# Two token tiles summed in PSUM over all rounds, first U products ahead of the last gate store, last normalisation in groups, and TensorE's round loop written out

## The chip, the cores and the metric

The kernel runs on one core of a Trainium2 chip. A core has five engines with instruction streams of their own: TensorE (matmul), VectorE, ScalarE, GpSimd and SyncE (SP); they wait for each other by semaphores. The metric is the device time of one execution in microseconds (us); lower is better.

## What is computed

An encoder layer over 1280 tokens of width 1024 (256 of a prompt, 1024 of a sample), in float32. Its second half, on which the change bears, is a retrieval over 16384 single-neuron experts: each token looks up 128 of them (8 heads, 16 each) and sums their outputs.

```python
s_top, i_top = lax.top_k(sc, PEER_TOPK)
...
best, pos = lax.top_k(cand, PEER_TOPK)
eidx = jnp.take_along_axis(cidx, pos, axis=-1)
g = jax.nn.softmax(best, axis=-1)
act = jax.nn.gelu(jnp.einsum('td,thkd->thk', xc, u[eidx]).astype(jnp.float32))
coef = (g * act).astype(xc.dtype)
return jnp.einsum('thk,thkd->td', coef, v[eidx])
...
x = layer_norm(DEEPNORM_ALPHA * x + peer(...), ln2_g, ln2_b)
```

## The kernel before

The 1280 tokens are ten tiles of 128. The first 1600 us or so hold attention, Fourier mixing and the expert lookups, with the two prompt tiles done altogether. The rest is the mixed part, in which eight tiles are worked off in two ways at once.

Five tiles (5 to 9, `ND` = 5) take the dense way: their gates were spread beforehand into a matrix of all 16384 experts (`spread_gates` in memory, one 128x640 block for each of the 128 columns j). All experts of a column are computed for all 640 tokens. A round is four columns (`ROUND` = 4), so there are 32 rounds (`NR`). In a round TensorE does U products for each column e = 0 to 3 (`activations`, L1333: 48 matmuls of 320 tokens; float32 operands are split in a high and a low part, three products each), into PSUM `twin[0]` and `twin[1]` by turns. ScalarE applies GELU (`hid`), VectorE multiplies by the gates (L1815), ScalarE makes the high half `ah`, VectorE the low half `al` (L1820). Then TensorE sums over the four columns times V (`sums`, L1344: for each of the five tiles 24 matmuls of 512 columns, into `acc[t]`, a pair of banks), and VectorE adds each finished tile from PSUM to `xn` (L1827), five additions a round. `acc` is `twin[2], twin[3], twin[0], twin[1], twin[2]`. The low halves of U and V are VectorE's too (L1575, L1581).

Three tiles (2 to 4) take the sparse way, on engines that the dense one leaves free: GpSimd fetches the U or V row of each looked-up expert (L711) into a ring of 5, later 8 buffers, and VectorE multiplies and reduces it (L1781, `v == 0`) or adds it scaled (L1792). These "slots" (128 a half, six halves, bounded by `HALF_AT`) and 70 pieces of the last two lookups (rounds 0 to 4 and 6 to 11, `PIECES_AT`) are the side items. `DVE_ORDER` writes VectorE's order within a round by hand: a `1` is one side item, `g`, `l`, `u`, `v` the dense steps, `a0` to `a3` additions, `*` all items left, and `p` the addition of the last tile of the round before. Each U column needs its high half (ScalarE, `u_hi`) and low half (`u_lo`) before its products; three buffers (`U_SLOTS`) hold them.

SP issues the loads in one order: U columns (L537), gate blocks (L542), V (L547), held scores of the two late lookups (L552), and before them the stores of the spread gates, 4 MB each (L525). ScalarE's stream waits for `started` (VectorE, after the halves of x) and for both halves of `spread_gates` (`g_out`) before the first `u_hi`. The mixed part ends with a normalisation of the eight tiles: all statistics (L1397, L1398), one square root by ScalarE (L1040), then two passes for each tile (L1407, L1409) and its store.

TensorE's stream runs the rounds in a loop of ten passes of three rounds, and two rounds behind it.

## Time and profile before

| | |
|---|---|
| median of 3 runs | 3473.86 us (3467.19 to 3475.79) |
| profiled execution | 3469.63 us, of which span 3467.4 us |
| TensorE busy | 3012.8 us (87%) |
| VectorE busy | 3007.1 us (87%) |
| ScalarE busy | 964.9 us (28%) |
| GpSimd busy | 1979.5 us (57%) |
| DMA, mean | 276 GB/s |

"Idle before" in a row is the time that the engine stood ahead of the instruction, with what ended it; "issue" is time in which it waited for nothing that the profile shows. Times are from the span's start.

### The profile page before, as it was taken

To read this page: it belongs to the slowest core of one execution; us is meant where nothing else is said; L and a number is where in the kernel's file an instruction comes from. 1 tells how busy PE (TensorE), PEld (TensorE's weight loads), DVE (VectorE), ACT (ScalarE), POOL (GpSimd) and SP (SyncE) were. 2 spreads that over 40 slices of the span, in tenths; PEclk is the share of its full clock that TensorE was granted. 3 is DMA by queue.
4 is the path that set the end of the run, shared out by engine and by line. 5 is a ranking of instruction groups with operands and counts; after the bars stand their busy time and mean duration, and the time that the engine had idled before them with its cause. 6 is when DMAs were issued, how large, how long until landed. Compare 5 with 4: busy or idle time off the path is not lost.

```text
span 3467.4 us, 44758 instructions
## 1 busy us (share of the span) xinstructions
PE 3012.8 (87%) x15342; PEld 2408.0 (69%) x15342; DVE 3007.1 (87%) x5561; ACT 964.9 (28%) x1636; POOL 1979.5 (57%) x1660
## 2 busy tenths in 40 slices
PE   8899995777995047786999899999999999999995
PEld 5464442554485036666899789888989999898985
DVE  5359879997999988787999799989899999989999
ACT  1310010563011038785131222222213122222211
POOL 0005777433657668885544545566566667766662
PEclk9799998999998569998999999999999999999998
DMA  8108999545899806558888878789999999999995
GB/s 277 42 26 286 394 396 402 170 129 215 317 352 409 346 11 138 122 122 267 274 299 281 306 271 315 271 325 326 352 323 357 335 345 350 338 346 326 348 331 197
DMA packets 449490, 956.71 MB, mean 276 GB/s; under 512 B 193648, under 2 KB 220400, under 8 KB 448752
## 3 DMA queue, kind: packets, MB, share of 16 engines
q0 software_dynamic: 184320, 671.17, 53.5%
q1 hardware_dynamic: 264944, 282.56, 24.3%
q8 instruction: 137, 2.24, 0.3%
q14 instruction: 89, 0.73, 0.1%
HBM read 902.24 MB, written 51.38 MB: 275 GB/s over the span
## 4 chain that ended last, share of the span: by engine, by line
PE 36%; DVE 11%; DMA 4%; issue 3%; POOL 1%; ACT 0%; SPq 0%; DVEq 0%; POOLq 0%; ACTq 0%
PE twin L1333 18%; PE twin L1344 18%; DVE peer_sb L1792 1%; DVE xln L1792 1%; POOL big L685 1%; DVE ul_sb L1575 1%; DVE vl_sb L1581 1%; DVE xln L1827 1%; DMA late_sb<-in_pu,idx_sb 1%; DVE gate_sb L1815 1%; DMA xln<-in_pu,idx_sb 1%; DVE xln L1781 1%; DMA spread_gates<-big 1%; DVE late_sb L1781 1%; DVE al_sb L1820 1%
## 5 line engine op out<-in xcount | busy, mean ns | idle before, releaser
L1333 PE MATMUL twin<-xh_sb,uh_sb 128*128 128x320 f32 x2048 | 471.1, 311 | 45.5 <-DVE ul_sb L1575 39.0
L1333 PE MATMUL twin<-xl_sb,uh_sb 128*128 128x320 f32 x2048 | 469.8, 311 | 0.0
L1333 PE MATMUL twin<-xh_sb,ul_sb 128*128 128x320 f32 x2048 | 469.2, 311 | 0.0
L711 POOL DMA_INDIRECT late_sb<-in_pv,idx_sb x212 | 303.7, 1433 | 178.2 <-DVE xln L1792 62.4
L1344 PE MATMUL twin<-vh_sb,ah_sb 128*128 128x512 f32 x1280 | 394.9, 390 | 3.4 <-issue 3.4
L1344 PE MATMUL twin<-vl_sb,ah_sb 128*128 128x512 f32 x1280 | 394.4, 389 | 0.0
L1344 PE MATMUL twin<-vh_sb,al_sb 128*128 128x512 f32 x1280 | 394.2, 389 | 0.0
L711 POOL DMA_INDIRECT late_sb<-in_pu,idx_sb x210 | 293.5, 1398 | 176.0 <-DVE big L1781 116.9
L1333 PEld LDWEIGHTS twin<-xh_sb,uh_sb 128*128 128x128 f32 x2048 | 345.9, 189 | 51.6 <-issue 47.8
L1333 PEld LDWEIGHTS twin<-xh_sb,ul_sb 128*128 128x128 f32 x2048 | 345.3, 189 | 0.0
L1333 PEld LDWEIGHTS twin<-xl_sb,uh_sb 128*128 128x128 f32 x2048 | 345.3, 189 | 0.0
L685 POOL TENSOR_SCALAR big<-small,big 128x128 f32<-128x128 f32 x320 | 284.1, 900 | 66.7 <-ACT big L724 42.0
L724 ACT ACTIVATE gate_sb<-twin 128x640 f32<-128x640 f32 x128 | 89.0, 695 | 795.6 <-PE twin L1333 795.4
L633 POOL DMA_INDIRECT big<-in_pv,idx_sb x184 | 188.2, 1023 | 170.1 <-issue 55.4
L1344 PEld LDWEIGHTS twin<-vl_sb,ah_sb 128*128 128x128 f32 x1280 | 240.2, 188 | 50.4
L1344 PEld LDWEIGHTS twin<-vh_sb,al_sb 128*128 128x128 f32 x1280 | 240.2, 188 | 50.3
L1344 PEld LDWEIGHTS twin<-vh_sb,ah_sb 128*128 128x128 f32 x1280 | 238.4, 188 | 52.7 <-issue 5.6
L1781 DVE CUSTOM_DVE_ANT_0 late_sb<-late_sb,peer_sb 128x1024 f32<-128x1024 f32 x210 | 250.8, 1218 | 16.0 <-DMA late_sb<-in_pu,idx_sb 15.8
L1827 DVE TENSOR_TENSOR xln<-xln,twin 128x1024 f32<-128x1024 f32 x160 | 191.5, 1213 | 47.1 <-PE twin L1344 42.9
L711 POOL DMA_INDIRECT xln<-in_pu,idx_sb x116 | 168.0, 1449 | 106.6 <-DVE big L1781 76.7
L711 POOL DMA_INDIRECT xln<-in_pv,idx_sb x114 | 169.0, 1482 | 104.2 <-DVE peer_sb L1792 40.3
L1302 PE MATMUL twin<-big 128*128 128x128 f32 x1280 | 193.7, 298 | 30.8 <-POOL big L685 22.4
(264 smaller groups left out, 6250.7 us busy)
## 6 DMA issues: line engine op xcount, KB each, us to landing
u_raw<-in_ut SPq DMA_DIRECT2D x128, 512.0 KB, 7.1
v_raw<-in_pv SPq DMA_DIRECT2D x128, 512.0 KB, 9.0
spread_gates<-wbuf SPq DMA_DIRECT2D x5, 4096.0 KB, 20.8
spread_gates<-big SPq DMA_DIRECT2D x5, 4096.0 KB, 20.9
gate_sb<-spread_gates SPq DMA_DIRECT2D x64, 320.0 KB, 6.2
big<-spread_gates SPq DMA_DIRECT2D x64, 320.0 KB, 5.1
wbuf<-in_dft_sample SPq DMA_DIRECT2D x4, 2048.0 KB, 20.4
xln<-in_x SPq DMA_DIRECT2D x10, 512.0 KB, 7.5
```

The costliest lines, as they stand in the source:

```text
L633: pool.indirect_dma_start(row_p(n), None, (pu, pv)[v], bass.IndirectOffsetOnAxis(ap=idx[:, t, c:c + 1], axis=0))\
L685: last = pool.tensor_scalar(hot[:, 0, 4 * (b % 2) + k, :], iota_row, slot_t[:, 0, t:t + 1], slot_t[:, 2, t:t + 1], ALU.is_equal, ALU.mult)
L711: pool.indirect_dma_start(ring[k], None, (pu, pv)[v], bass.IndirectOffsetOnAxis(ap=idx[:, NG_P + g, c:c + 1], axis=0))\
L724: return nc.scalar.activation(dst, src, func, **kw)
L1302: last = nc.tensor.matmul(bank(6 + b % 2)[:, k * P:(k + 1) * P], hot[:, 0, r, :], hot[:, 1, r, :], start=True, stop=True)
L1333: last = nc.tensor.matmul(act_psum[e % 2][:, h, 0:HN], lhs[k_u][:, k, :], rhs[:, k, h * HN:(h + 1) * HN], start=(k == 0 and rhs is xh and ...
L1344: last = nc.tensor.matmul(acc[t][:, 512 * h:512 * h + 512], lhs[:, e, toks], rhs[:, e, 512 * h:512 * h + 512], start=(e == 0 and n == 0), ...
L1575: nc.vector.tensor_tensor(ul_sb[k][:, :], u_raw[k][:, :], uh_sb[k][:, :].bitcast(F32), ALU.subtract)\
L1581: nc.vector.tensor_tensor(vl[:, e, :], vr[:, e, :], vh[:, e, :].bitcast(F32), ALU.subtract)\
L1781: nc.vector.tensor_tensor_reduce(ring[k], ring[k], xcur, 1.0, 0.0, ALU.mult, ALU.add, act[:, c:c + 1]).then_inc(row_used[k], 1)
L1792: nc.vector.scalar_tensor_tensor(out=into, in0=ring[k], scalar=coef[:, c:c + 1], in1=into, op0=ALU.mult, op1=ALU.add).then_inc(row_used[k], 1)
L1827: nc.vector.tensor_tensor(xn[:, NG + t, :], xn[:, NG + t, :], acc[t][:, :], ALU.add).then_inc(y_add, 1)
```

## The change

- `acc` becomes `twin[2], twin[3], twin[1], twin[0], twin[1]`. Tiles 0 and 1 (`WHOLE` = 2) accumulate in PSUM over all 32 rounds (`start` in the first, `stop` in the last) and are added once at the end. The order within a round's sums: tiles 0 and 1 for e = 0 to 2, tiles 2 and 3, tiles 0 and 1 for e = 3, tile 4. Tile 4 waits for tile 2's addition; column 0 of the next round for tile 3's, column 1 for tile 4's.
- SP: the last gate store ahead of held scores and V, `load_u(2)` ahead of the wait for that store; the second load of held scores from the start of round 6 to the end of round 5's list. ScalarE waits for `g_out[1]` only ahead of `load_x(0)`, which moves behind the first GELU.
- The last normalisation runs in six groups (`LAST_PARTS`), the first inside round 31; the last half's side items are spread so that round 31 has half as many as the others.
- TensorE's 32 rounds are written out.

```diff
+WHOLE = 2
+LAST = [*range(NT_P, NG), *(NG + t for t in (2, 3, 0, 1, 4))]
+LAST_PARTS = [(0, 2), (2, 3), (3, 4), (4, 5), (5, 7), (7, 8)]
-             "a0 a1 1 1 a2 1 1 1 a3 *")
+             "n 1 1 m a0 1 1 1 a1 *")
-        gains_s = (wbuf[:, 0:D], wbuf[:, D:2 * D])
+        gains_s = (big[:, 18 * D:19 * D], big[:, 19 * D:20 * D])
-        acc = [twin[2], twin[3], twin[0], twin[1], twin[2]]
+        acc = [twin[2], twin[3], twin[1], twin[0], twin[1]]
-            ends = [total * (r + 1 - mine[0]) // len(mine) - sum(pieces[mine[0]:r + 1]) for r in mine]
+            share = [2 if r < NR - 1 else 1 for r in mine]
+            ends = [total * sum(share[:r + 1 - mine[0]]) // sum(share) - sum(pieces[mine[0]:r + 1]) for r in mine]
...
             load_u(1)
+            store_gates(ND - 1, 1)
             sp.wait_ge(held_out, 16 * NH)
             load_held(0)
             for e in range(ROUND):
                 load_v(0, e)
-            store_gates(ND - 1, 1)
+            sp.wait_ge(started, 1)
+            load_u(2)
             sp.wait_ge(g_out[1], 16 * (ND + 1))
             for c in range(2):
                 load_gates(c)
-            sp.wait_ge(started, 1)
-            load_u(2)
...
-                for n in range(1, NH):
-                    if q == HELD_AT[n]:
-                        load_held(n)
                 for k in range(ROUND):
...
+                for n in range(1, NH):
+                    if q == HELD_AT[n] - 1:
+                        load_held(n)
...
                 gelu(0)
+                if q == 0:
+                    act_e.wait_ge(g_out[1], 16 * (ND + 1))
+                    load_x(0)
...
-            for m in range(2):
-                act_e.wait_ge(g_out[m], 16 * (ND + 1))
             for c in range(3):
                 u_hi(c)
-                if c == 0:
-                    load_x(0)
...
                 if e < 2:
-                    pe.wait_ge(y_add, q * ND + (e + 3))
+                    pe.wait_ge(y_add, q * NA + (ND - 1 + e))
...
-                pe.wait_ge(y_add, q * ND + ND)
-                for t in range(2):
+                for t in range(WHOLE):
                     for e in range(ROUND - 1):
                         if t == 0:
                             ready(e)
                         part(t, e)
-                ready(ROUND - 1)
-                for t in range(2):
-                    part(t, ROUND - 1).then_inc(y_mm, 1)
-                for t in range(2, ND):
-                    if t < 4:
-                        pe.wait_ge(hid_done, q * ROUND + (t + 3))
-                    else:
-                        pe.wait_ge(y_add, q * ND + (ND + 1))
+                pe.wait_ge(hid_done, q * ROUND + (ROUND + 2))
+                for t in range(WHOLE, ND - 1):
                     for e in range(ROUND):
+                        if t == WHOLE and e == ROUND - 1:
+                            ready(e)
                         last = part(t, e)
                     last.then_inc(y_mm, 1)
+                for t in range(WHOLE):
+                    last = part(t, ROUND - 1)
+                    if final:
+                        last.then_inc(y_mm, 1)
+                pe.wait_ge(y_add, q * NA + (ND + 1))
                 for e in range(ROUND):
+                    last = part(ND - 1, e)
+                last.then_inc(y_mm, 1)
...
-            with pe.Fori(0, NR // U_SLOTS) as i:
-                for j in range(U_SLOTS):
-                    peer_round(i * U_SLOTS + j, j)
-            for j in range(NR % U_SLOTS):
-                peer_round(NR - NR % U_SLOTS + j, j)
+            peer_round(0, 0, first=True)
+            for q in range(1, NR - 1):
+                peer_round(q, q)
+            peer_round(NR - 1, NR - 1, final=True)
...
+            def last_part(n):
+                a, b = LAST_PARTS[n]
+                own = slice(NT_P + a, NT_P + b)
+                for p in range(a, b):
+                    t = LAST[p]
...
+                    for j in range(2):
+                        link(nc.vector.bn_stats(stats[:, t, 6 * j:6 * j + 6], xn[:, t, 512 * j:512 * j + 512]))
+                    link(nc.vector.bn_aggr(mv[:, NT_P + p, :], stats[:, t, :]))
+                nc.vector.tensor_scalar(veps[:, own], mv[:, own, 1], EPS, None, ALU.add).then_inc(var_done, 1)
...
+            for n in range(1, len(LAST_PARTS)):
+                last_part(n)
+                last_rows(n)
```

## Rows read from the trace of the kernel before

**Rows 1.** The chain of waits, by time: start us, us, what.

```profile
1616.06 30.54 PE twin L1333 x192
...
1673.82 28.16 PE twin L1333 x192
...
1958.04 17.73 DMA look_sb<-held_scores
...
2335.53 9.73 PE twin L1333 x48
...
2372.49 28.16 PE twin L1333 x192
2400.65 27.23 PE twin L1344 x120
...
3374.87 28.16 PE twin L1333 x192
```

**Rows 2.** TensorE's timeline: start us, us, line, tiles, shapes, count, [idle before].

```profile
1920.18 0.53 PE L1333 MATMUL twin<-xh_sb,uh_sb 128*128 128x320 f32 x2 [3.59 <-DVE ul_sb L1575]
...
1988.26 0.87 PE L1333 MATMUL twin<-xh_sb,uh_sb 128*128 128x320 f32 x2 [9.49 <-DVE ul_sb L1575]
...
2335.53 0.87 PE L1333 MATMUL twin<-xh_sb,uh_sb 128*128 128x320 f32 x2 [6.29 <-DVE ul_sb L1575]
...
2985.11 0.56 PE L1333 MATMUL twin<-xh_sb,uh_sb 128*128 128x320 f32 x2 [0.97 <-issue]
```

**Rows 3.** VectorE's waits, 1740 to 2400: us, times, longest.

```profile
DVE look_sb L1599 <- DMA look_sb<-held_scores: 10.9, 1, 10.9
```

**Rows 4.** Timeline of SP's queue at the start of the mixed part.

```profile
1583.02 0.83 SPq L537 DMA_DIRECT2D u_raw<-in_ut  x2
...
1584.37 1.90 SPq L547 DMA_DIRECT2D v_raw<-in_pv  x4
1591.82 0.40 SPq L525 DMA_DIRECT2D spread_gates<-big  x1
...
1614.26 11.58 SPq L537 DMA_DIRECT2D u_raw<-in_ut  x2
```

**Rows 5.** Timeline of VectorE there.

```profile
1599.45 3.10 DVE L1764 TENSOR_SCALAR xln<-xln 128x1024 f32<-128x1024 f32 x5
...
1622.88 1.22 DVE L1781 CUSTOM_DVE_ANT_0 peer_sb<-peer_sb 128x1024 f32<-128x1024 f32 x1
...
1636.13 1.22 DVE L1575 TENSOR_TENSOR ul_sb<-u_raw,uh_sb 128x1024 fp32r<-128x1024 f32 x1
```

**Rows 6.** Timeline of ScalarE there.

```profile
1620.64 1.06 ACT L724 ACTIVATE uh_sb<-u_raw 128x1024 fp32r<-128x1024 f32 x1 [4.14 <-DMA u_raw<-in_ut]
1621.72 1.28 ACT L724 ACT_TABLE_LOAD   x1
1625.51 0.71 ACT L724 ACTIVATE gate_sb<-twin 128x640 f32<-128x640 f32 x1 [2.51 <-PE twin L1333]
```

**Rows 7.** Landing times: of the gate stores (L525), and issues of 1583 to 1600.

```profile
DMA to landing us min/median/max: 20.7/20.9/21.6
...
v_raw<-in_pv SPq DMA_DIRECT2D x4, 512.0 KB, 9.8
```

**Rows 8.** Timeline of VectorE around the start of round 12.

```profile
2295.82 2.35 DVE L1827 TENSOR_TENSOR xln<-xln,twin 128x1024 f32<-128x1024 f32 x2
...
2318.20 1.30 DVE L1781 CUSTOM_DVE_ANT_0 peer_sb<-peer_sb 128x1024 f32<-128x1024 f32 x1 [4.95 <-DMA peer_sb<-in_pu,idx_sb]
```

**Rows 9.** Timeline of VectorE at the end.

```profile
3428.63 1.42 DVE L1397 BATCH_NORM_STATS2 small<-xln 128x6 f32<-128x512 f32 x2
...
3443.48 0.17 DVE L1401 TENSOR_SCALAR small<-small 128x8 f32<-128x8 f32 x1
...
3444.17 1.28 DVE L1407 SCALAR_TENSOR_TENSOR xln<-xln,small,wbuf 128x1024 f32<-128x1024 f32 x1
...
3463.10 1.28 DVE L1409 SCALAR_TENSOR_TENSOR xln<-xln,small,wbuf 128x1024 f32<-128x1024 f32 x1
```

More of the change, by code:

```diff
@@ L405, in build @@
             spent[k] += 1
+        NA = ND - WHOLE
         def place_of(t):
@@ L579, in _ @@
                         load_gates(q * ROUND + k + 2)
-            sp.wait_ge(h_mm, NK - 1)
+                for n in range(1, NH):
+                    if q == HELD_AT[n] - 1:
+                        load_held(n)
+            sp.wait_ge(h_mm, NK - 2)
             for rows, v in zip(gains_s, (ln2_g, ln2_b)):
                 sp.dma_start(rows, v.partition_broadcast(P)).then_inc(gain_in[2], 16)
-            for t in range(NT_P, NT):
-                sp.wait_ge(y_done, t + 1)
+            for n, t in enumerate(LAST):
+                sp.wait_ge(y_done, NT_P + n + 1)
                 sp.dma_start(out[t * P:(t + 1) * P, :], xn[:, t, :]).then_inc(y_out, 16)
@@ L1030, in _ @@
             act_e.wait_ge(started, 1)
[L1031 to L1032 removed]
             for c in range(3):
                 u_hi(c)
[L1035 to L1036 removed]
             for q in range(NR):
                 peer_round(q)
[L1039 to L1040 removed]
+            for n, (a, b) in enumerate(LAST_PARTS):
+                act_e.wait_ge(var_done, 6 + n)
+                nc.scalar.activation(std[:, NT_P + a:NT_P + b], veps[:, NT_P + a:NT_P + b], ACT.Sqrt).then_inc(std_done, 1)
         @block.tensor
@@ L1336, in activations, with sums @@
                 last.then_inc(h_mm, 1)
-            def sums(q):
+            def sums(q, first, final):
                 def part(t, e):
                     toks = slice(t * P, (t + 1) * P)
+                    begins = e == 0 and (t >= WHOLE or first)
+                    ends = e == ROUND - 1 and (t >= WHOLE or final)
                     for n, (lhs, rhs) in enumerate(((ah, vh), (ah, vl), (al, vh))):
@@ L1345, in part @@
                                 acc[t][:, 512 * h:512 * h + 512], lhs[:, e, toks],
-                                rhs[:, e, 512 * h:512 * h + 512], start=(e == 0 and n == 0),
-                                stop=(e == ROUND - 1 and n == 2))
+                                rhs[:, e, 512 * h:512 * h + 512], start=(begins and n == 0), stop=(ends and n == 2))
                     return last
@@ L1821, in lo_part, with add, add_whole @@
                     .then_inc(al_done, 1)
-            def add(q, t):
-                dve.wait_ge(y_mm, q * ND + t + 1)
-                dve.wait_ge(y_add, q * ND + t + 1)
+            def add(q, k):
+                t = WHOLE + k
+                dve.wait_ge(y_mm, q * NA + k + 1 + (WHOLE if q == NR - 1 and t == ND - 1 else 0))
+                dve.wait_ge(y_add, q * NA + ND + k)
                 nc.vector.tensor_tensor(xn[:, NG + t, :], xn[:, NG + t, :], acc[t][:, :], ALU.add).then_inc(y_add, 1)
+            def add_whole(t):
+                dve.wait_ge(y_mm, (NR - 1) * NA + NA - 1 + t + 1)
+                nc.vector.tensor_tensor(xn[:, NG + t, :], xn[:, NG + t, :], acc[t][:, :], ALU.add)\
+                    .then_inc(wholes, 1)
+                dve.wait_ge(wholes, t + 1)
             looks = []
@@ L1864, in peer_round @@
                         add(q, int(what[1]))
+                    elif what == "n":
+                        if q == NR - 1:
+                            last_part(0)
+                    elif what == "m":
+                        if q == NR - 1:
+                            last_rows(0)
                     else:
```

50 lines of the change are left out of this document (31 added, 19 removed).

## Prediction

> **What bounds the kernel now.** I read the page first: its shares (table above) show TensorE and VectorE equally busy, so no average decides. The chain of waits in order of time then splits the part the change touches into rounds [rows 1]: from 1616.06 to about 3430 us there are 32 rounds, each of 192 matmuls of U products and 120 matmuls of sums. A round that waits for nothing takes 28.16 + 27.23 = 55.38 us (starts at 2372.49 and, with its sums from 2400.65, the next at 2427.87). 32 of those would be 1772 us; the stretch lasts 1814. The missing 42 us are what the change can win inside the rounds. From 3430 on VectorE alone works until the end.
>
> TensorE's timeline shows where the 42 us are [rows 2]: three long waits for a low half of U (3.59, 9.49, 6.29 us, in rounds 5, 6 and 12), each followed by U products that start slowly, and short gaps of 0.3 to 1.6 us put down to "issue" at starts of every third round (the one of 2985.11 is an example; eight in all, 6.5 us). Those eight stand exactly where the loop over three rounds jumps back. VectorE, not TensorE, makes the three long waits: its waits in rounds 2 to 12 are led by 10.9 us for one load of held scores [rows 3].
>
> **The change, part by part.** I sum against the profiled execution (3469.63 us, span 3467.4), which lies 4.2 us under the median 3473.86 and inside the runs' spread.
>
> *Start of round 0.* Before, the order on SP's queue was: U columns 0 and 1, held scores, four V loads, all at 1583 to 1586, then the last 4 MB store of gates at 1591.82, and U column 2 after `started` and the store's landing, at 1614.26 [rows 4]. TensorE began at 1616.06. Now ScalarE no longer waits for that store before it splits column 0. VectorE finishes its five scalings at 1602.55 [rows 5], then makes the low half (1.2 us), so TensorE begins near 1604, 12 us sooner. It can do columns 0 and 1 (until about 1620). Column 2 is the question. The store is now issued ahead of the held scores, the V loads and column 2: 1.0 + 2.0 + 0.5 MB queue behind 4 MB. That one queue keeps order is what a row shows: held scores issued at 1958.04 behind four V loads needed 17.73 us [rows 1]. The store needs 20.9 us from issue to landing in the median [rows 7], so it lands near 1612.7. Before, the same bytes plus one more half megabyte (two U columns, held scores, V: 4.0 MB) took some 12 us, from 1583.02 to the last V load, issued at about 1586 with 9.8 us to landing in the median [rows 4, 7]; so column 2 lands at 1621 to 1623 if it has the engines alone, and near 1625 as the expert rows, which begin to arrive at 1617, share them. I take 1624.8, as in this kernel U loads and rows run together all the time.
>
> Then ScalarE, in order: column 2's high half 1.06, table load 1.28, the GELU 0.71, x for the expert rows 1.04 (a copy like column 2's) = 4.1 us [rows 6]. VectorE's own round 0 waits for that last one: it starts at 1628.9, against 1622.88 before [rows 5]. From there VectorE needed 14.5 us until the low half of column 3 stood (1622.88 to 1637.35) [rows 5], now 1643.4. TensorE does column 3 in 7.04 us from 1643.5, after 6 us of idleness; after the 6.29 us wait of round 12 the 48 products took 9.7 us instead of 7.04 [rows 1, 2], a quarter of 28.16, so 2 to 2.6 us more. The sums of round 0 start at 1652.6 instead of 1646.6: **+6 us** (bounds: +1 with column 2 at 1621, +8 with it at 1626.5). The 12 us gained by the first products are thus idleness again.
>
> The Trainium skill, page "DMA: Bandwidth & Descriptors", section "Queues, rings and completion order", says that a DMA engine takes the descriptors of one queue in ring order and alternates between queues. The 17.73 us row agrees with the first half. If the rule did not hold here, column 2 would land some 6 us after its issue at 1599.5 and the start would gain about 12 us instead of losing 6; by the alternation it is 1625 rather than 1621.
>
> *Joined sums.* Tiles 0 and 1 stay in PSUM for all rounds, so VectorE adds three tiles a round instead of five: 2 x 1.14 us less of its roughly 52 to 56 us of work. The rest of the sums is the same 120 matmuls, in another order. Rounds 1 to 12 had 34.1 us beyond the free 55.38 each [rows 1]; without the three long waits (19.4 us and their slow restarts) and the jumps some 6 us are left, spread over rounds 7 to 11, about 1.2 us each: less 2.3, VectorE is under TensorE's pace. Two windows become narrower. Tile 4 now sits in the bank pair of tile 2, so its sums (21.8 us after the sums begin, 49.96 us into the round) wait for tile 2's addition, whose sums end 13.6 us in. In round 11 VectorE came to its pair of additions at 2295.82, 45.2 us into the round [rows 8], among the latest of them; now two side items (2.3 us) stand ahead of it, so it would end at 48.7, 1.3 us early. And column 1 of the next round waits for tile 4's addition: window 7.04 us, work 1.3. Both at nothing; if that cover goes, a microsecond costs a microsecond and a slow restart.
>
> *The long waits.* Round 6: the second load of held scores moves from the start of round 6 to about 31 us into round 5, 31 us sooner; even at 17.73 us it lands in time. Its 10.9 us are more than the 9.49 us of TensorE's wait, so that goes, with its slow restart. Round 5 has 27 expert rows in a ring of five and no lookups; VectorE comes to it 1 us sooner with its ring full, which takes the 3.59 us to about 1.2. Round 12: the first row of the new tile can only be fetched when the last row of the old one is used and VectorE stood 4.95 us for it until 2318.20, 10.3 us into the round [rows 8]. VectorE now finishes that last row some 4.5 us before the round instead of about 2 after it, which takes 6.5 us from a wait of 6.29 [rows 2]. I leave 3 us for what remains in rounds 1 to 12 (bounds 0 and 12: nothing, or rounds 5 and 12 as before plus a little). Those rounds lasted 698.7 us (1673.82 to 2372.49), 12 free ones are 664.6 [rows 1]: 34.1 - 3 = **-31 us**.
>
> *The loop.* Between the starts at 2372.49 and 3374.87 there are 18 rounds, 1002.4 us against 996.8 free [rows 1]: all of the **-5.5 us** is at five jumps. Written out, nothing jumps; instruction traffic stays as it is, since the loop's body was read anew in every pass. Bounds: 0 and -5.5. (The jumps of rounds 6, 9 and 12 are in the 31 already.)
>
> *The end.* Before: round 31 starts at 3374.87, the span ends 92.55 us later. Its tail is VectorE's: eight statistics (1.70 each), one square root round (0.69, 3443.48 to 3444.17), eight rows at 2.52, then 3.0 for the last store [rows 9]. Now two tiles are done inside round 31, which also has 15 side items instead of 26 (the last half is split 28, 28, 29, 28, 15; in those other rounds VectorE has 3 more and had some 2 to 4 us of waiting or slack behind its work). Tile 3's sums end at 3422.1 on the old clock; addition 3423.4; merge 1.2; then single-tile groups of 1.70 + 0.69 + 2.52 = 4.9: three end at 3439.4; the group of two with two additions 2.5 + 3.4 + 0.69 + 5.04 = 11.6, 3451.0; last addition and group 6.2, 3457.2; store, 3460.3. That is 85.4 us after the round's start: **-7.1 us** (-5 to -8).
>
> **Sum:** +6.0 - 31.1 - 5.5 - 7.1 = -37.7 us: 3431.9 against the profiled execution, 3436.2 against the median; I forecast the middle, **3434 us**. Its own bounds: best +1 - 34 - 5.5 - 8 = -46.5, 3424; worst +8 - 22 - 0 - 5 = -19, 3453 (all four at once; 3447 with two).
>
> **Rivals.** (a) *The start pays in full.* If column 2 is there when column 1 ends, the sums begin some 12 us sooner than before, not 6 later: 18 less, 3416 us. For it: the store's last quarter might overlap the loads; against it, the row of 17.73 us. 10%. (b) *Rows, not additions, bound rounds 1 to 12.* Round 12's 4.95 us for a row [rows 8] shows such a wait; a VectorE with fewer additions just waits longer, rounds 5 and 12 keep their waits and slow restarts (5 + 9 us): 3448 us. 15%. (c) *Slower: the pinched bank pair.* If VectorE reaches tile 2's addition later than 48.6 us into a round, TensorE stalls before tile 4 in each round. It decides the sign at 37.7 / 31 = 1.2 us a round; at 2 us a round (VectorE at 50.6 in every round, against 41 to 45 plus 2.3) it would be 62 - 38, 3496 us. 3%. (d) *The change doesn't do what it says:* gaps at every third round stay although no jump is left, because the blocks of instructions come late in themselves: 3439 us. Against it, all eight gaps stand at jumps. 7%. The forecast has 65%.
>
> The page "Runtime: NRT & Kernel Launch" of the Trainium skill, section "Instruction fetch mechanics", says that a taken branch breaks the sequential reading ahead; the gap ahead of 2985.11 [rows 2], at such a jump, agrees.
>
> **Range and chances.** 3422 to 3450: it holds the forecast's bounds but the extreme corner, (b) and (d), and leaves out (a) and (c). Faster by over 0.3% (10 us, what a measurement of this kernel can tell) 93%, within 0.3% 4%, slower 3%.
>
> **What the new profile would show.** TensorE starts near 1604 and stands still twice between 1620 and 1644; sums of round 0 from about 1652; no "issue" gap at rounds 15, 18, 21, 24, 27; no wait of VectorE for held scores; three additions a round, VectorE waiting for TensorE ahead of them; 85 us from the last round's start to the end. The forecast is wrong if column 2 lands before 1620, or if TensorE waits for the addition's line ahead of sums.

## The result and the profile after

| | before | after |
|---|---|---|
| median | 3474.41 us (3463.66 to 3481.72, 17 runs) | 3462.42 us (3452.87 to 3469.13, 17 runs) |
| ratio, 95% interval | | 0.9966 (0.9958 to 0.9974) |
| profiled execution | 3469.63 us | 3466.46 us |

Faster by 12 us, a third of the 38 that the forecast summed. The page after, its span, its shares and its costliest group (line, tiles, shape, count, busy and mean of one, idle before them):

```profile
span 3464.7 us, 44354 instructions
PE 3012.1 (87%) x15308; PEld 2417.6 (70%) x15342; DVE 2939.9 (85%) x5509; ACT 966.7 (28%) x1641; POOL 1963.2 (57%) x1660
L1341 PE MATMUL twin<-xh_sb,uh_sb 128*128 128x320 f32 x2048 | 472.4, 312 | 43.7 <-DVE ul_sb L1586 16.0
```

TensorE's work is unchanged, VectorE's is 67 us less (3007.1 before). TensorE is still idle 43.7 us ahead of U products: the places of the idleness moved.

To find them, the span is cut by events: the issue of the last gate store on SP's queue (but for the order of SP's loads the code ahead of it is the same in all kernels here, yet it came between 1588 and 1601 us in the profiled executions, so each is read from that issue on), the starts of rounds, and the span's end.

| us | before | after | change | forecast |
|---|---|---|---|---|
| ahead of the store's issue | 1591.82 | 1600.76 | +8.9 | 0 |
| store's issue to round 1 | 81.8 | 91.8 | +10.0 | +6.0 |
| rounds 1 to 12 (free: 664.6) | 698.7 | 678.7 | -20.0 | -31.1 |
| rounds 13 to 30 (free: 996.8) | 1002.4 | 1007.0 | +4.6 | -5.5 |
| round 31 to the end | 92.7 | 86.4 | -6.3 | -7.1 |

Without the first line, which changes from run to run, the stages give -11.7 us; the medians differ by 12.0. SP's queue after, at the start (start us, duration us, line, tiles, count), against [rows 4]:

```profile
1591.69 0.83 SPq L545 DMA_DIRECT2D u_raw<-in_ut  x2
1600.76 0.40 SPq L533 DMA_DIRECT2D spread_gates<-big  x1
1601.20 18.70 SPq L560 DMA_DIRECT2D look_sb<-held_scores  x1
1619.94 2.76 SPq L555 DMA_DIRECT2D v_raw<-in_pv  x4
1622.74 0.68 SPq L545 DMA_DIRECT2D u_raw<-in_ut  x1
```

The issue of held scores alone holds SP for 18.70 us; column 2 is not even issued until 22.0 us after the store. Their landing (KB each, us from issue to landing, issues of 1600 to 1630):

```profile
look_sb<-held_scores SPq DMA_DIRECT2D x1, 1024.0 KB, 24.8
```

The chain of waits there, and then the timelines of TensorE, ScalarE and VectorE (idle time and its releaser in brackets):

```profile
1622.74 14.61 DMA u_raw<-in_ut
...
1656.01 9.48 PE twin L1341 x48
1665.49 4.56 PE twin L1354 x20
```

```profile
1612.83 0.87 PE L1341 MATMUL twin<-xh_sb,uh_sb 128*128 128x320 f32 x2 [7.46 <-issue]
...
1640.59 0.87 PE L1341 MATMUL twin<-xh_sb,uh_sb 128*128 128x320 f32 x2 [11.78 <-ACT gate_sb L732]
1656.01 0.87 PE L1341 MATMUL twin<-xh_sb,uh_sb 128*128 128x320 f32 x2 [6.69 <-DVE ul_sb L1586]
...
1994.15 0.53 PE L1341 MATMUL twin<-xh_sb,uh_sb 128*128 128x320 f32 x2 [3.42 <-DVE ul_sb L1586]
...
2334.26 0.88 PE L1341 MATMUL twin<-xh_sb,uh_sb 128*128 128x320 f32 x2 [4.31 <-DVE ul_sb L1586]
...
2560.25 0.53 PE L1341 MATMUL twin<-xh_sb,uh_sb 128*128 128x320 f32 x2 [1.58 <-DVE ul_sb L1586]
...
2617.60 0.53 PE L1341 MATMUL twin<-xh_sb,uh_sb 128*128 128x320 f32 x2 [1.74 <-issue]
```

```profile
1637.38 1.06 ACT L732 ACTIVATE uh_sb<-u_raw 128x1024 fp32r<-128x1024 f32 x1 [27.05 <-DMA u_raw<-in_ut]
```

```profile
1641.43 1.23 DVE L1792 CUSTOM_DVE_ANT_0 peer_sb<-peer_sb 128x1024 f32<-128x1024 f32 x1 [1.74 <-ACT peer_sb L732]
```

Column 2 lands 36.6 us after the store's issue. From round 1 on no gap stands at a round's start. All of TensorE's waits there begin some 21 us into a round, ahead of column 3, for VectorE's low half of it: rounds 6 (3.42), 11 (1.51), 12 (4.31), 16, 17 and 28 to 31 (0.55 to 2.03, 8.5 together with 16 and 17). In rounds 13 to 30 of before there was none. Some of these rows name "issue" as what ended the wait; the low half of column 3 is what the stream waits for at that place.

A wait also costs more than it lasts. Before the wait of 4.31 us in round 12 TensorE ran at full clock; around its end the granted clock fell to half (the 1.2 GHz level) for 6.8 us, which this table of two stretches shows (busy time of the engines, granted clock, DMA share, GB/s):

```profile
2333.30:2340.10 6.80, 5.84 (x22) 5.87 (x23) 6.80 (x9) 3.23 (x4) 4.81 (x4) 0.50 1.03 408
2340.10:2372.00 31.90, 31.90 (x154) 27.21 (x153) 26.49 (x39) 5.15 (x6) 20.34 (x14) 1.00 0.91 321
```

This is the "slow restart" of the prediction. VectorE's waits from 2370 to 3370 us (what for, us in total, times, longest), first before, then after:

```profile
DVE xln L1827 <- PE twin L1344: 36.9, 18, 4.2
...
DVE late_sb L1781 <- DMA late_sb<-in_pu,idx_sb: 5.8, 7, 1.3
DVE peer_sb L1792 <- DMA late_sb<-in_pv,idx_sb: 3.3, 5, 1.2
```

```profile
DVE xln L1839 <- PE twin L1354: 61.9, 16, 6.9
...
DVE late_sb L1792 <- DMA late_sb<-in_pu,idx_sb: 10.1, 11, 1.5
DVE xln L1803 <- DMA late_sb<-in_pv,idx_sb: 7.7, 7, 2.6
DVE peer_sb L1803 <- DMA late_sb<-in_pv,idx_sb: 5.7, 8, 1.3
```

The table by windows for 2652 to 3233 us (busy time of the engines, clock, DMA share, GB/s) says how full the DMA engines are (their share was 0.94 in the same window of before, too):

```profile
2652.00:3233.00 581.00, 580.45 (x3302) 533.28 (x3301) 514.72 (x600) 143.14 (x172) 396.99 (x270) 1.00 0.94 345
```

VectorE has more time: it stands 62 us for TensorE's last sum instead of 37. Yet over all its groups it stands 36 us for expert rows instead of 17, and those waits all lie in the first 21 us of a round, where column 3's low half has no slack. The end, against [rows 9], is as forecast: single groups of 4.84 us, from statistics to statistics:

```profile
3434.21 1.41 DVE L1914 BATCH_NORM_STATS2 small<-xln 128x6 f32<-128x512 f32 x2
...
3439.04 1.41 DVE L1914 BATCH_NORM_STATS2 small<-xln 128x6 f32<-128x512 f32 x2
...
3460.35 1.28 DVE L1929 SCALAR_TENSOR_TENSOR xln<-xln,small,big 128x1024 f32<-128x1024 f32 x1
```

### The profile page after: what moved, and what is told of

Read it like the earlier page. It is cut to its first block, busy times and chain, and to the rows that moved or that the text cites. A ratio compares the mean times of both kernels' runs of the same rounds, so it can differ in the third digit from the quotient of the medians.

```text
span 3464.7 us, 44354 instructions
## 1 busy us (share of the span) xinstructions
PE 3012.1 (87%) x15308; PEld 2417.6 (70%) x15342; DVE 2939.9 (85%) x5509; ACT 966.7 (28%) x1641; POOL 1963.2 (57%) x1660
## 4 chain that ended last, share of the span: by engine, by line
PE 44%; DVE 4%; DMA 3%; issue 2%; POOL 2%; SPq 1%; ACT 0%; DVEq 0%; POOLq 0%; ACTq 0%
PE twin L1354 23%; PE twin L1341 21%; POOL big L693 1%; DMA late_sb<-in_pu,idx_sb 1%; SPq L560 1%; DMA xln<-in_pu,idx_sb 1%; DMA late_sb<-in_pv,idx_sb 0%; DVE peer_sb L1803 0%; DMA u_raw<-in_ut 0%; DVE ul_sb L1586 0%; DVE xln L1803 0%; DMA xln<-in_pv,idx_sb 0%; DVE vl_sb L1592 0%; DMA peer_sb<-in_pv,idx_sb 0%; DVE small L1914 0%
## 5 line engine op out<-in xcount | busy, mean ns | idle before, releaser
L1341 PE MATMUL twin<-xh_sb,uh_sb 128*128 128x320 f32 x2048 | 472.4, 312 | 43.7 <-DVE ul_sb L1586 16.0
L719 POOL DMA_INDIRECT late_sb<-in_pu,idx_sb x210 | 303.4, 1445 | 169.4 <-DVE big L1792 110.9
L719 POOL DMA_INDIRECT late_sb<-in_pv,idx_sb x212 | 294.3, 1388 | 164.6 <-issue 58.0
L719 POOL DMA_INDIRECT xln<-in_pu,idx_sb x116 | 158.9, 1370 | 102.5 <-DVE big L1792 74.5
L732 ACT ACTIVATE big<-twin 128x512 f32<-128x512 f32 (+1 forms) x226 | 126.5, 589 | 316.6 <-PE twin L1088 112.8
```

What stands on the lines that cost most here:

```text
L719: pool.indirect_dma_start(ring[k], None, (pu, pv)[v], bass.IndirectOffsetOnAxis(ap=idx[:, NG_P + g, c:c + 1], axis=0))\
L732: return nc.scalar.activation(dst, src, func, **kw)
L1341: last = nc.tensor.matmul(act_psum[e % 2][:, h, 0:HN], lhs[k_u][:, k, :], rhs[:, k, h * HN:(h + 1) * HN], start=(k == 0 and rhs is xh and ...
```

## The experiments

Kernels named a_ are edits of the changed kernel, b_ of the one before. Ratios are to the kernel before on the same chip. Stage times (us) are worked out as in the table above, each from one profiled execution. Their sums and the ratios agree within 7 us (a_late_add: within 9), and rounds 13 to 30 took 1007.0, 1012.9 and 1010.8 us in three kernels with the same code there (after, a_order, a_order_u2): a difference of a few us in one stage is not shown by one row.

| | ratio (95%) | store to round 1 | 1 to 12 | 13 to 30 | end |
|---|---|---|---|---|---|
| before | 1 | 81.8 | 698.7 | 1002.4 | 92.7 |
| after | 0.9966 (0.9958 to 0.9974) | 91.8 | 678.7 | 1007.0 | 86.4 |
| a_order | 0.9936 (0.9923 to 0.9950) | 81.0 | 675.3 | 1012.9 | 86.4 |
| a_order_u2 | 0.9933 (0.9916 to 0.9950) | 81.4 | 676.0 | 1010.8 | 86.5 |
| a_loop | 0.9994 (0.9982 to 1.0006) | 89.6 | 684.2 | 1013.0 | 88.6 |
| b_written | 0.9979 (0.9970 to 0.9988) | 81.0 | 695.0 | 998.5 | 94.0 |
| b_held | 0.9991 (0.9979 to 1.0003) | 82.0 | 692.9 | 1006.7 | 93.5 |
| a_unjoined | 1.0005 (0.9993 to 1.0016) | 91.4 | 687.1 | 1010.9 | 88.0 |
| a_even | 0.9966 (0.9955 to 0.9977) | 90.4 | 674.8 | 1002.1 | 93.6 |
| a_tune | 0.9955 (0.9937 to 0.9972) | 88.8 | 682.7 | 1007.6 | 87.3 |
| a_less_gates | 0.9938 (0.9917 to 0.9959) | 91.2 | 676.1 | 1005.2 | 86.8 |
| a_fewer_rows | 0.9920 (0.9893 to 0.9946) | 91.5 | 676.4 | 996.8 | 85.1 |
| a_v_split | 0.9917 (0.9902 to 0.9933) | 91.3 | 679.2 | 996.8 | 85.1 |
| b_v_split | 0.9992 (0.9981 to 1.0004) | 81.8 | 689.7 | 1005.7 | 92.7 |
| a_unjoined_v_split | 0.9969 (0.9959 to 0.9979) | 91.4 | 690.0 | 998.3 | 89.4 |
| a_order_v_split | 0.9915 (0.9902 to 0.9928) | 80.8 | 679.2 | 996.8 | 85.1 |
| a_late_add | 1.0012 (0.9998 to 1.0027) | 90.7 | 689.6 | 1018.6 | 89.4 |

**The store's place in SP's queue (a_order).**

```diff
             load_u(1)
-            store_gates(ND - 1, 1)
...
                 load_v(0, e)
+            store_gates(ND - 1, 1)
```

> The changed kernel with one step of SP's queue put back: held scores and V ahead of the last gate store, as before; U column 2 still ahead of the wait for that store, ScalarE still free to start early. Theory Q (column 2 is late only because it stands behind 3 MB of loads that stand behind the store, and because the queue takes no further transfers while the store's are in it): column 2 lands within 3 us of the store, VectorE's round 0 starts 28 to 30 us after the store's issue (40.7 in the changed kernel, 31.1 before), the first sums start about 52 us after it (64.6, 54.6): 10 to 13 us faster than the changed kernel. Rival: the expert rows or the gates are what is late; then it gains under 3 us.

The median is 3454.37 us (before 3474.61). From the store's issue to round 1 it took 80.95 us, 10.8 less than after. SP's queue:

```profile
1590.67 0.43 SPq L560 DMA_DIRECT2D look_sb<-held_scores  x1
1591.14 2.03 SPq L555 DMA_DIRECT2D v_raw<-in_pv  x4
1597.71 0.40 SPq L533 DMA_DIRECT2D spread_gates<-big  x1
1605.28 13.55 SPq L545 DMA_DIRECT2D u_raw<-in_ut  x1
```

The whole loss at the start was the store ahead of the held scores and V: this kernel starts as the one before does (81.8), no sooner. The long issue goes to whatever stands first behind the store: now column 2's, 13.55 us.

**Column 2 ahead of the store too (a_order_u2).** The diff is against a_order.

```diff
             load_u(1)
+            load_u(2)
...
-            sp.wait_ge(started, 1)
-            load_u(2)
```

> The changed kernel with held scores and V ahead of the last gate store, as before, and U column 2 ahead of them too: its raw buffer is free long before the rounds. Theory Q: nothing that round 0 needs stands behind the 4 MB store but the gates and the expert rows. TensorE does columns 0, 1 and 2 without a wait; VectorE's round 0 starts some 24 us after the store's issue (40.7 in the changed kernel, 30.7 with column 2 right behind the store, 31.1 before), the first sums start 46 to 48 us after it (64.6, 53.7, 54.6): 5 to 8 us faster than the version with column 2 behind the store, some 3447 us.

Median 3451.0 us; round 1 comes at 81.4 instead of 81.0 us after the store: nothing more, where 5 to 8 us were expected. Column 2 is there early, but TensorE stands 9.28 us ahead of column 3, released by VectorE, as in a_order (9.47). The profile shows what VectorE stands for: the first expert row. First GpSimd, then VectorE:

```profile
1615.88 0.35 POOL L610 IOTA look_sb<- 128x128 bf16 x1 [23.58 <-DMA spread_gates<-big]
1616.80 1.07 POOL L718 DMA_INDIRECT peer_sb<-in_pu,idx_sb  x1 [0.57 <-issue]
```

```profile
1624.20 1.23 DVE L1791 CUSTOM_DVE_ANT_0 peer_sb<-peer_sb 128x1024 f32<-128x1024 f32 x1 [15.78 <-DMA peer_sb<-in_pu,idx_sb]
```

GpSimd's stream, in all kernels here, waits for both halves of `spread_gates` (`pool.wait_ge(g_out[m], ...)`) before it fetches the first row. So that row is fetched 22.5 us after the store's issue (1616.80 against 1594.29), and VectorE's round 0 starts 29.9 us after it, against 31.1 before and 30.7 in a_order. As long as that wait stands, the order of SP's other loads can hardly make it start sooner; what an earlier fetch of the rows would bring was not tried.

**The loop, back in the changed kernel (a_loop), and alone out of the one before (b_written).**

```diff
-            for q in range(1, NR - 1):
-                peer_round(q, q)
+            with pe.Fori(0, (NR - 2) // U_SLOTS) as i:
+                for j in range(U_SLOTS):
+                    peer_round(i * U_SLOTS + (j + 1), j + 1)
```

```diff
-            with pe.Fori(0, NR // U_SLOTS) as i:
-                for j in range(U_SLOTS):
-                    peer_round(i * U_SLOTS + j, j)
-            for j in range(NR % U_SLOTS):
-                peer_round(NR - NR % U_SLOTS + j, j)
+            for q in range(NR):
+                peer_round(q, q)
```

> The changed kernel with TensorE's rounds 1 to 30 in a loop of ten passes of three; rounds 0 and 31 stand outside. Theory L (each jump back costs TensorE 0.4 to 1.6 us where nothing else is waited for): gaps put down to issue at starts of rounds 4, 7, 10 and on, nine in all; 4 to 9 us slower than the changed kernel. Rival M (a gap at a round's start only takes the place of a wait for column 3's low half 21 us later, as VectorE is the later one): under 2 us slower.

> The kernel before with TensorE's 32 rounds written out and nothing else changed. Theory L (a jump back costs by itself; the changed kernel with its rounds in a loop again lost 9 us): the gaps at starts of rounds 6, 9, 12 and on, 6.6 us plus 0.2 each, are gone: 5 to 9 us faster. Rival M (VectorE is late 21 us later in the round anyway): the gaps reappear as waits for column 3's low half: under 2 us faster.

a_loop: 3471.89 us, slower than after by the ratios 0.9994 and 0.9966, some 10 us, a little over theory L. Its gaps stand at rounds 4, 7, 10, ..., 28, one for each jump, 13.1 us together:

```profile
1854.31 0.56 PE L1341 MATMUL twin<-xh_sb,uh_sb 128*128 128x320 f32 x2 [0.93 <-issue]
...
3214.75 0.56 PE L1341 MATMUL twin<-xh_sb,uh_sb 128*128 128x320 f32 x2 [2.56 <-issue]
```

The profile puts five of the nine down to an addition of VectorE, as it does the one of round 27 in the kernel before (1.57 us). That is tile 4's, for which column 0 does not wait: in round 19 of a_loop tile 3's addition was done at 2701.0, the last sum at 2705.6, and the products began at 2707.27.

b_written: 3468.52 us (before 3476.12), 7 us faster, no gap at a round's start, and no wait for column 3 in rounds 13 to 30. That part of the change does what was forecast.

**The second load of held scores alone (b_held).**

```diff
-                for n in range(1, NH):
-                    if q == HELD_AT[n]:
-                        load_held(n)
                 for k in range(ROUND):
...
+                for n in range(1, NH):
+                    if q == HELD_AT[n] - 1:
+                        load_held(n)
```

> The kernel before with the second load of held scores at the end of round 5's list of SP and nothing else changed. My forecast's step: VectorE's 10.9 us wait in round 6 and TensorE's 9.5 us with its slow restart go, 9 to 12 us faster. Rival C (the turn to the coefficients at the start of round 6 makes VectorE late in any case, as in the changed kernel, where TensorE still waited 3.4 us in round 6): 5 to 8 us faster.

Median 3472.54 us (before 3476.12), some 3 us faster, which the interval (0.9979 to 1.0003) does not tell from nothing, and less than either expectation. VectorE's 10.9 us wait [rows 3] is gone, but TensorE's wait in round 6 only fell from 9.49 [rows 2] to 6.28:

```profile
1984.79 0.87 PE L1333 MATMUL twin<-xh_sb,uh_sb 128*128 128x320 f32 x2 [6.28 <-DVE ul_sb L1575]
```

In round 6 VectorE waits 6.7 us for rows ahead of that low half (4.3 in after), and its waits from 1740 to 2400 us are now led by rows:

```profile
DVE xln L1781 <- DMA xln<-in_pu,idx_sb: 10.8, 9, 3.7
DVE late_sb L1781 <- DMA late_sb<-in_pu,idx_sb: 8.7, 6, 4.1
```

**Five additions a round again (a_unjoined).** The accumulators, the waits and `sums` as before, all else of the change kept:

```diff
-        acc = [twin[2], twin[3], twin[1], twin[0], twin[1]]
+        acc = [twin[2], twin[3], twin[0], twin[1], twin[2]]
...
-              "n 1 1 m a0 1 1 1 a1 *")
+              "a0 a1 n 1 1 m a2 1 1 1 a3 *")
```

> The changed kernel with the sums as before: five additions a round, old banks, old order within the sums; start, held load, grouped normalisation and written-out rounds stay. Theory J (VectorE's 2.3 us a round are what made rounds 1 to 12 faster): 8 us slower or more than the changed kernel, most of it in rounds 7 to 12. Theory O (what stalls TensorE is VectorE's fixed order in the first 21 us of a round, ten side items ahead of column 3's low half, and the additions saved come after that, where VectorE now waits for TensorE instead, 80.7 us in all against 40.5): under 5 us slower.

Median 3475.36 us (before 3476.12): without the joined sums nothing is left of the gain. By the stages they are worth 8.4 us in rounds 1 to 12 and 1.6 at the end; the 3.9 in rounds 13 to 30 are no more than kernels with the same code differ by. TensorE waits for column 3 in rounds 28 to 31 here too (1.36 to 3.88 us), but not in rounds 16 and 17.

**The last half's items spread evenly (a_even), and two items fewer ahead of column 3 (a_tune).**

```diff
-            share = [2 if r < NR - 1 else 1 for r in mine]
+            share = [1 for r in mine]
```

```diff
-DVE_ORDER = ("p 1 1 1 1 1 1 g0 1 l0 1 1 1 u3
+DVE_ORDER = ("p 1 1 1 1 1 g0 1 l0 1 1 u3
```

> The changed kernel with the last half's side items split evenly again (25 or 26 a round instead of 28, 28, 29, 28, 15). Theory R (the rows of the side items arrive too slowly for 28 of them in a round, so VectorE is late with column 3's low half in rounds 28 to 31): the waits of TensorE in rounds 28 to 31, 5.2 us and their slow restarts (7.7 us in all), go; the last round gets 11 more items, 13 us of VectorE work, of which it waited for 7.8 us already, so the end grows by 5 to 9 us. Net 0 to -3 us. Rival S (these waits are the rounds' own, whatever the split): they stay, and the kernel is 5 to 9 us slower.

> The changed kernel with two of the ten side items ahead of column 3's low half moved to the end of the round's order (two ones less before u3, taken up by the star). Theory O (the order within a round, not the sum of VectorE's work nor the arrival of rows as such): TensorE's waits for column 3's low half in rounds 6, 11, 16, 17 and 28 to 31 go, those of rounds 0 and 12 shrink by 2.4 us: 10 to 16 us faster than the changed kernel. Rival R (rows arrive too slowly for a round's items wherever they stand): VectorE is as late at the next round's start, under 4 us faster.

a_even: 3463.76 us, no difference; rounds 27 to 30 gain 4.2 us and the end loses 7.2, so the three extra items a round were not free. a_tune: 3460.15 us, by the ratio 0.0011 (4 us) under after, with intervals that overlap: theory O, 10 to 16 us, falls. Its waits only move: in round 6 TensorE now stands 6.58 us at column 1, for tile 4's addition, instead of 3.42 at column 3.

**What makes the rows late (a_less_gates, a_fewer_rows, a_v_split).**

```diff
-                sp.dma_start(g_in_two[c % 2], gates[c]).then_inc(g_in[c % 2], 16)
+                n = TD if c < 2 else P
+                sp.dma_start(g_in_two[c % 2][:, 0:n], gates[c][:, 0:n]).then_inc(g_in[c % 2], 16)
```

```diff
+                if n >= PHASE_2 + 2 * RING and n % 5 == 4:
+                    pool.dma_start(ring[k][:, 0:64], (pu, pv)[v][0:P, 0:64]).then_inc(row_in[k], 16)
+                    continue
```

```diff
-                for e in range(ROUND):
-                    if q:
-                        load_v(q, e)
+                if q:
+                    load_v(q, 0)
                 for k in range(ROUND):
                     if q * ROUND + k + 3 < NK:
                         load_u(q * ROUND + k + 3)
+                    if q and k == 0:
+                        for e in range(1, ROUND):
+                            load_v(q, e)
```

> The changed kernel whose gate blocks after the first two are loaded for 128 of 640 tokens only, the rest stays from before; the output is not the layer's. It takes 1.0 of some 19 MB a round off the DMA engines and changes nothing for TensorE, ScalarE, VectorE. Theory B (DMA throughput bounds the rows): the waits of TensorE for column 3's low half in rounds 6, 11, 12, 16, 17 and 28 to 31 shrink by more than half, some 8 to 15 us less. Rival A (a row's own latency and the ring of 5 or 8 buffers bound them) or rival W (VectorE's work does): the waits stay, under 4 us.

> The changed kernel in which every fifth expert row from round 12 on is not fetched: a small transfer of 64 columns from fixed rows stands in its place, VectorE does the same work on what the buffer holds; the output is not the layer's. Theory R (supply of rows: bytes, descriptors and the wait for a free buffer together make VectorE late with column 3's low half): in rounds 13 to 31 TensorE's waits for it (rounds 16, 17, 28 to 31 in the changed kernel, 12 us with slow restarts) go altogether, VectorE's waits for rows fall by more than half. Rival W (VectorE's own work ahead of that point, 28 items in the last rounds): the waits in rounds 28 to 31 stay at over 5 us. Rounds 0 to 12 stay as they are either way.

> The changed kernel with three of the four V loads of a round moved on SP's queue behind the load of U column 3. Now four V loads (2 MB) leave at a round's start, just when VectorE begins ten side items and column 3 is about to be loaded. Theory V (this burst makes rows and column 3 late): TensorE's waits for column 3's low half in rounds 11, 16, 17, 28 to 31 shrink by more than half; 6 to 12 us faster than the changed kernel. Rival (rows are late at any time, or ScalarE now waits for V): within 3 us, or slower with waits ahead of the sums.

a_less_gates leaves out four fifths of each gate block after the first two: 3454.72 us, but the waits of rounds 16, 17 and 26 to 31 stay (0.57 to 1.61 us; only round 29 has none), so theory B falls. By the ratios it is some 10 us under after, by the stages 5, from two executions and with intervals that touch; where that comes from is open. a_fewer_rows leaves out a fifth of the expert rows: 3448.02, and rounds 13 to 30 are free, 55.38 us each. The V split moves no byte and leaves nothing out: 3446.75 us (before 3477.87), and rounds 13 to 30 are free as well. Its chain there has no wait, and VectorE's waits for rows from 2370 to 3370 us are 4.9 us instead of 36:

```profile
2358.95 28.16 PE twin L1343 x192
2387.10 27.23 PE twin L1356 x120
```

```profile
DVE xln L1841 <- PE twin L1356: 62.6, 15, 6.9
DVE gate_sb L1828 <- DMA gate_sb<-spread_gates: 16.6, 14, 2.6
...
DVE peer_sb L1805 <- DMA xln<-in_pv,idx_sb: 3.4, 1, 3.4
DVE late_sb L1794 <- DMA late_sb<-in_pu,idx_sb: 0.9, 2, 0.5
DVE xln L1805 <- DMA late_sb<-in_pv,idx_sb: 0.6, 1, 0.6
```

So in rounds 13 to 30 it is the order: four V loads (2 MB) at once at a round's start, with rows behind them. A fifth fewer rows is a cure as well; the order is the one that costs nothing. The gates now come later (16.6 us of waits), where nothing depends on it. The waits in rounds 6 (3.25) and 12 (5.62) stay.

**The V split in the kernel before, and without joined sums (b_v_split, a_unjoined_v_split).** The same edits as above.

> The kernel before, with nothing but the four V loads of a round split: one ahead of the next U column, three behind it. Theory: the V loads' 2 MB burst delays the expert rows at the start of each round in the kernel before as well, but there it was TensorE's loop and the additions in VectorE's queue that hid it in rounds 13 to 31 (996.8 free against 1002.4, all of it at the loop's jumps), so rounds 13 to 31 stay as they are and rounds 1 to 12 gain 0 to 5 us: 3471 to 3476, no change that can be measured. Rival: VectorE's lateness for the low half of U came mostly from this burst, in the old kernel too, and the joined sums were only needed because of it: rounds 1 to 12 then lose 15 us or more of their 34 us beyond free ones, 3458 or less.

> The changed kernel with the V loads split as in the run before it, and with the sums not joined (five additions a round instead of three, as in the kernel before). It tells what the two additions saved each round are worth once the burst of V loads is gone. Theory: they are worth about as much as with the burst, since VectorE is the later engine in rounds 5 to 12 either way: 8 us in rounds 1 to 12, little in rounds 13 to 30, so 10 to 13 us above the V split with joined sums: 3457 to 3460. Rival: the joined sums only cover for the burst; without it VectorE has slack enough for five additions, and the time is within 3 us of the joined one, 3447 to 3450.

b_v_split: 3469.49 us (before 3472.17), no difference that counts; in its profile rounds 1 to 12 gain 9.0 us, and rounds 13 to 30 give 3.3 back, at the loop's five jumps (gaps of 7.6 us together against 4.0). a_unjoined_v_split: 3463.02 us. By the ratios 0.9969 and 0.9917 the joined sums are worth some 18 us once the burst is gone (0.0052 of 3474), more than either theory said. With it they are worth 14 (0.0039); the difference of the two is within the intervals, so whether part of what they save is spent on waiting for rows isn't shown.

**The last addition later (a_late_add).** If VectorE's 62 us of standing at tile 4's addition let the ring of rows fall behind, three items ahead of it should help.

```diff
-DVE_ORDER = ("p 1 1 1 1 1 1 g0
+DVE_ORDER = ("1 1 1 p 1 1 1 g0
```

> The changed kernel with the addition of tile 4 in VectorE's queue put behind the first three side items of the next round instead of ahead of all of them. Of 1000 us, 62 went in the changed kernel to VectorE waiting at this addition for TensorE's last sum, against 37 before, with five fetched rows standing in the ring and GpSimd unable to fetch more; right after, rows came late (36 us of waits against 16). Theory: the time the joined sums saved VectorE is spent standing there, and the ring falls behind because nothing is used up in it; with three items ahead of the wait GpSimd fetches three rows before the burst of V loads begins, the waits of rounds 16, 17 and 28 to 31 (8.5 us) mostly go, and the time is 3454 to 3458, ratio 0.994 or below. Rival: the rows are late because of the burst alone, wherever VectorE stands; then the waits stay and the time is within 3 us of the changed kernel's 3462 (ratio 0.996 to 0.997).

Median 3476.67 us (before 3471.88), 14 to 16 slower than after, against both expectations. VectorE no longer stands for the sum (3.9 us), it stands for rows instead, 95 us over all groups, and in rounds 6 and 12 the addition comes so late that column 1 waits for it:

```profile
DVE late_sb L1792 <- DMA late_sb<-in_pu,idx_sb: 35.4, 26, 4.9
DVE xln L1792 <- DMA xln<-in_pu,idx_sb: 21.9, 12, 5.2
...
DVE xln L1839 <- PE twin L1354: 3.9, 2, 3.4
```

```profile
1979.40 0.87 PE L1341 MATMUL twin<-xh_sb,uh_sb 128*128 128x320 f32 x2 [6.35 <-DVE xln L1839]
...
2326.64 0.87 PE L1341 MATMUL twin<-xh_sb,uh_sb 128*128 128x320 f32 x2 [7.95 <-DVE xln L1839]
```

That theory falls: VectorE came to its rows earlier and waited longer for them. Why it also ends later isn't settled; the stage times overstate it, as the profiled execution (3486.47) is 10 us above the median.

**Both cures together (a_order_v_split), and again beside the V split alone (both_again, v_split_again).**

> The changed kernel with both cures together: the last 4 MB store of gates goes back behind the held scores and the V loads at the start, and in each round three of the four V loads (1.5 MB) go behind the next U column instead of ahead of it. Theory: the two sit in different stretches and add. The first alone brought the start of round 1 from 91.8 to about 81 us behind the store's issue, the second alone took every wait out of rounds 13 to 31. So the start of round 1 comes at +81, rounds 1 to 12 last 676 to 679 us, rounds 13 to 30 last 996.8, the end 85 to 86.5: 10 us under the V split alone, about 3437 us, ratio 0.989. Rival: the two are the same few microseconds seen twice (with the start earlier, rows come late in round 1 to 6 instead): 3445, no better than the V split alone.

> The V split alone a second time, beside the version with both cures on one chip. Their medians came from different chips (ratios to the kernel before 0.9917 and 0.9915, each with an interval of 0.0015), while their profiles, read from the store's issue on, differ by 10.5 us. If the profiles are right, this one is some 10 us slower than its neighbour; if the time ahead of the store grows by what the start gains, the two agree within 3 us.

> The version with both cures a second time, on the same chip as the V split alone. Theory: the start's 10 us come through, and it is 8 to 11 us faster than the V split alone. Rival: what the start gains is paid ahead of the store (the issue of the last store came at 1588.3 in the V split's profile and at 1596.2 with both), and the two are within 3 us.

The first time 3441.45 us (before 3472.17), by its ratio of 0.9915 no better than the V split alone (0.9917). On one chip: both 3441.42 (ratio 0.9904, 0.9886 to 0.9922), the V split alone 3448.59 (0.9919, 0.9901 to 0.9936). From the store's issue on the profiles give 1842.6 (3439.6 - 1597.0) and 1853.0 us (3446.2 - 1593.24), 10.4 apart (1841.9 and 1852.4 the first time); the medians 7.2, and the intervals of the ratios overlap. Rival: the gain is paid ahead of the store. The four changed kernels that issue the store last issue it at 1596.3 us on average, the eleven others at 1594.5, a small difference beside the 12 us between single ones. By the profiles the cures add up; the medians leave it open whether all of it comes through. The two medians of this version are the lowest here: 31 and 36 us under the kernel before.

## Why the forecast was wrong

The direction was right, the sum was not: -12 us instead of -38, and the time lies above the range of 3422 to 3450. Step by step:

- **Start of round 0: +10.0, forecast +6 (bounds +1 to +8).** The mechanism was the forecast's: TensorE began 12.1 us after the store's issue as said, stood still twice, and column 2 decided. Mis-sized was its landing: 36.6 us after the store, where 33.0 was summed (1624.8 against 1591.82). The rest of the chain, from the landing to the sums, took 28.1 us against 27.8 forecast. What was missing is that SP itself stood 18.70 us in one issue, so V and column 2 were issued only when the store was landing; the forecast queued them as if they were issued at once. a_order confirms that the store's place is the cause; SP's standing and the queue's order are not told apart by a run. The Trainium skill, page "DMA: Bandwidth & Descriptors", section "Queues, rings and completion order", has a queue's descriptors taken in ring order; the 24.8 us that the held scores needed behind the store agree. Rival (a) fell, and not for the reason weighed: it had the sums begin some 12 us sooner once column 2 is early. In a_order_u2 column 2 is early, and the sums begin 54.1 us after the store, 54.6 before. GpSimd's wait for the same store, which neither the forecast nor (a) had, holds the first expert row and with it VectorE's round 0.
- **The long waits: rounds 1 to 12 gave 20.0, forecast 31.1.** Failed: "Its 10.9 us are more than the 9.49 us of TensorE's wait, so that goes". One wait was removed and the rows behind it were late too: b_held still shows 6.28 us, with 6.7 us of VectorE's waits for rows ahead of it. With the joined sums 3.42 stays. The step for round 12 put 6.5 us of gain against 6.29 of wait; 4.31 was left, with a slow restart (half clock for 6.8 us), as VectorE waits there for rows whatever it saves (peer_sb's longest 3.9 us). With five additions a round it was 4.57 (a_unjoined): what the additions save bought 0.3 us there. Round 5 was right, and gave more than said. Rival (b), that rows bound these rounds, describes rounds 6, 11 and 12.
- **The loop: rounds 13 to 30 lost 4.6, forecast -5.5.** The five gaps went, as a_loop and b_written show from both sides. The forecast read all eight gaps as "issue"; the largest (1.57, round 27) stands in the profile under VectorE's addition, but it went as well. Failed was that the step ended there: "all of the -5.5 us is at five jumps" took the rest as free. The new waits for column 3 cost 10.2 us over free rounds (1007.0 - 996.8). The parts of them that runs show: 4.2 us from the uneven split of side items, which the forecast had costed at nothing for its cover of 2 to 4 us (a_even), and all of them only with the V loads in one burst (a_v_split). Every kernel with joined sums, the burst and all its rows waits in round 16 or 17 or both, and none with five additions a round does (b_held has one such wait of 1.01 us, in round 19); the waits of rounds 28 to 31 stand with five additions too, where the split is uneven (a_unjoined). Why fewer additions make VectorE late there is open; it isn't the place where VectorE waits (a_late_add).
- **The end: -6.3, forecast -7.1.** Right: of the 86.4 us 1.3 are the wait in round 31 itself; in a_v_split, without it, the end is 85.1, forecast 85.4.
- **Joined sums.** That additions cost nothing at the pinched bank pair held: no wait for the addition ahead of sums in after (rival (c) fell). Where it came, in rounds 6 and 12 of a_tune and a_late_add, it stood ahead of column 1. Rival (d) fell with the gaps.

The forecast counted gains at the engine that ends a wait. In rounds 6 and 12, at the start and behind the jumps what came second was a transfer, and it was late too.

## What to carry to other kernels

A wait that is removed is worth only its lead over the next one: look at what else would have been late at that instruction, transfers above all. When VectorE gets time back in a kernel whose DMA engines are 94% busy, it goes into waits for data; then the order of the loads can be worth as much as the work saved (three loads moved behind one: 14 to 17 us, by medians and by ratios; two additions a round: 14). A large store in a queue is paid by the first loads issued behind it; put what the next stage needs ahead of it, and check the issuing engine's own row in the timeline. Then look for every stream that waits for that store: an early start of one engine is worth nothing (a_order_u2: 0.4 us from store to round 1) while another waits as before.

## What the runs showed of the hardware

- A load issued on SP right behind a 4 MB store whose landing takes 21 us held SP's queue engine for 18.70 us in its issue (1601.20), 13.55 in a_order; without the store ahead the same issue took 0.43 us.
- Four 512 KB loads on one queue at once delay gathers that GpSimd issues on another: VectorE's waits for rows fall from 36 to 4.9 us when three of the four are moved behind one load, with the same bytes.
- A jump back in TensorE's program costs 0.2 to 2.6 us in this kernel (a_loop's nine gaps, 13.1 us together).
- After a wait TensorE can run at half clock for some us: after the 4.31 us in round 12 the granted clock was 0.50 (1.2 GHz) until 2340.1, 6.8 us in all.
